# Wide products in two stages, an earlier cast in one, and unread products in the norms of a two-block transformer

## The edit

Three things change.

1. From the second turn of the 4th FFN's up projection (`up3`) and from turn 4 of the experts' (`exp_up`), and in both down projections, a weight block's high part is multiplied by the high and the low activations in one product of 512 columns; the low part by the high activations stays a product of 256 columns on the left half. The right half of the bank is then added: in the up projections ScalarE copies it out and VectorE adds, in the down projections VectorE adds both halves to `x`. In these up turns ScalarE makes the high part of the weights.
2. In the second branch (`branch_b`), ScalarE casts the unit that is four ahead, and VectorE's subtraction for it stands behind the merge of the tile instead of ahead of it.
3. At three places in every norm but the first, TensorE issues 3, 3 and 6 (or 4) products of 512 columns of the next stage's first weights into a bank whose content is overwritten.

```diff
+        h_both = h_all[:, :].rearrange("p (v k t) -> p k v t", v=2, k=KT)[:, :, :, 0:SEQ]
+        a_both = ...
+        e_both = ...
+        WIDE_FROM = {"up3": 1, "exp_up": GATES_FIRST // 2}
...
-                  + [("branch_b", n) for n in range(8)] + [("b_out", n) for n in range(LOOK)])
+                  + [("branch_b", n) for n in range(8)] + [("b_out", n) for n in range(LOOK + 1)])
...
+            def wide_turn(stage, i, last):     # ScalarE
+                for p in range(2):
+                    g = 2 * p
+                    act.wait_ge(units_done, i * 4 + FIRST[stage] + g + 1)
+                    act.wait_ge(inner_ready, i * 2 + INNER[stage] + p + 1)
+                    act.activation(right_copy(p, 0), lin[:, g, SEQ:TOK], ACT.Copy).then_inc(S("right_copied"), 1)
+                    wide_high(stage, i, g + 3, last)
+                    act.wait_ge(lin_read[g], i + READS[stage][g] + 1)
+                    act.activation(gbuf[p][:, 0:SEQ], gbuf[p][:, 0:SEQ], ACT.Silu).then_inc(S("wide_gate"), 1)
+                    wide_high(stage, i, g + 4, last)
+                    act.wait_ge(units_done, i * 4 + FIRST[stage] + g + 2)
+                    act.activation(right_copy(p, 1), lin[:, g + 1, SEQ:TOK], ACT.Copy).then_inc(S("right_copied"), 1)
...
                 if ph == "merge":              # ScalarE
+                    cast_high("branch_b", LOOK)
                     for n in range(8):
-                        cast_high(*(("branch_b", n + LOOK) if n + LOOK < 8 else ("b_out", n + LOOK - 8)))
+                        cast_high(*(("branch_b", n + LOOK + 1) if n + LOOK < 7 else ("b_out", n + LOOK - 7)))
                         act.wait_ge(S("merged"), n + 1)
...
+            def wide_pair(stage, i, p, split_unit):     # VectorE
+                g, t, since = gbuf[p][:, 0:SEQ], i * 2 + p, wide_count(stage, i, p)
+                dve.wait_ge(S("right_copied"), since * 2 + 1)
+                dve.wait_ge(units_done, i * 4 + FIRST[stage] + 2 * p + 1)
+                dve.tensor_tensor(g, lin[:, 2 * p, 0:SEQ], right_copy(p, 0), ALU.add).then_inc(lin_read[2 * p], 1)
+                split_unit(stage, i, 2 * p + 3)
+                split_unit(stage, i, 2 * p + 4)
+                if stage == "exp_up":
+                    ...
+                    link(dve.tensor_tensor(g, g, row, ALU.mult))
+                up = right_copy(p, 1)
+                dve.wait_ge(S("right_copied"), since * 2 + 2)
+                dve.tensor_tensor(up, lin[:, 2 * p + 1, 0:SEQ], up, ALU.add).then_inc(lin_read[2 * p + 1], 1)
+                ...
+                dve.tensor_tensor(g, g, up, ALU.mult).then_inc(S("wide_product"), 1)
+                ...
+                link(dve.tensor_copy(at(hi), g))
+                dve.tensor_tensor(at(lo), g, at(hi).bitcast(F32), ALU.subtract).then_inc(inner_ready, 1)
...
+                if stage in ("down3", "exp_down"):      # add_to_x, VectorE
+                    link(ins)
+                    right, xs = lin[:, b, SEQ:TOK], x[:, d, 0:SEQ]
+                    ...
...
+                    split_ahead("branch_b", 0)          # merge, VectorE
                     for n in range(8):
-                        split_ahead("branch_b", n)
-                        if n:
-                            merged_low(n - 1)
                         dve.wait_ge(units_done, FIRST["branch_b"] + n + 1)
...
                         dve.tensor_tensor(m, m, t, ALU.add).then_inc(S("merged"), 1)
-                    merged_low(7)
-                    out_stage("b_out", SEQ)
+                        split_ahead("branch_b", n + 1)
+                        merged_low(n)
+                    out_stage("b_out", SEQ, ahead=1)
...
+            def stationary_wide(b, slot, both, hi, start, stop):     # TensorE
+                out_, left = lin[:, b].rearrange("p (v t) -> p v t", v=2), lin[:, b, 0:SEQ]
+                last = len(hi) - 1
+                for n in range(len(hi)):
+                    a, low = whi[slot][:, n * P:(n + 1) * P], wlo[slot][:, n * P:(n + 1) * P]
+                    if n < last:
+                        pe.matmul(out_, a, both[n], start=start and n == 0, stop=False)
+                        pe.matmul(left, low, hi[n], start=False, stop=False)
+                    ...
...
                     pe.wait_ge(S("squares_added"), 7 + 6 * n)        # norm, TensorE
                     add_up(0, True, False)
+                    keep_busy(AFTER_NORM[ph], 3)
                     pe.wait_ge(S("last_squared"), n)
                     ins = add_up(KT - 1, False, True)
                 ins.then_inc(S("sums_done"), 1)
+                if src != "load":
+                    keep_busy(AFTER_NORM[ph], 3)
...
                 ins.then_inc(S("rstd_rows"), 1)
+                if src != "load":
+                    keep_busy(AFTER_NORM[ph], 6 if cols == TOK else 4)
+
+            def keep_busy(stage, times):
+                slot = ready(stage, 0, 0)
+                bank_free(stage, 0, 0)
+                for _ in range(times):
+                    pe.matmul(lin[:, 0], whi[slot][:, 0:P], whi[slot][:, 0:512], start=True, stop=True)
```

More of the change, by code:

```diff
@@ L408, in build_program, with right_copy, wide_count, high_count @@
         combine_rows = W(2 * EA, N_EXPERTS, SEQ)
+        h_both = h_all[:, :].rearrange("p (v k t) -> p k v t", v=2, k=KT)[:, :, :, 0:SEQ]
+        a_both = a_all[:, :].rearrange("p (v k t) -> p k v t", v=2, k=FF_TILES)[:, :, :, 0:SEQ]
+        e_both = a_all[:, 0:2 * EA].rearrange("p (v k t) -> p k v t", v=2, k=EXP_TILES)
+        WIDE_FROM = {"up3": 1, "exp_up": GATES_FIRST // 2}
+        def right_copy(p, up):
+            return std[p][:, SEQ * up:SEQ * (up + 1)]
+        WIDE_PAIRS = {"up3": 0, "exp_up": FF_TILES - 2}
+        WIDE_CASTS = {"up3": 0, "exp_up": 2 * FF_TILES - 7}
+        def wide_count(stage, i, p):
+            return i * 2 + (p - 2 * WIDE_FROM[stage] + WIDE_PAIRS[stage])
+        def high_count(stage, i, j):
+            return i * 4 + (j - 4 * WIDE_FROM[stage] - 2)
         def P_(name):
@@ L1197, in ffn, with wide_high @@
                     return
-                with act.Fori(GATES_FIRST // 2 if stage == "exp_up" else 0, COUNT[stage] // 4) as i:
-                    ffn_turn(stage, cols, i)
+                if stage in WIDE_FROM:
+                    last = COUNT[stage] // 4 - 1
+                    if stage == "up3":
+                        ffn_turn(stage, cols, 0)
+                    with act.Fori(WIDE_FROM[stage], last) as i:
+                        wide_turn(stage, i, False)
+                    wide_turn(stage, last, True)
+                    return
+                with act.Fori(0, COUNT[stage] // 4) as i:
+                    ffn_turn(stage, cols, i)
+            def wide_turn(stage, i, last):
[10 more added lines that the diff above has]
+                    act.activation(right_copy(p, 1), lin[:, g + 1, SEQ:TOK], ACT.Copy).then_inc(S("right_copied"), 1)
+            def wide_high(stage, i, j, last):
+                if last and j > 3:
+                    return
+                i, j = i + j // 4, j % 4
+                u0 = FIRST[stage] + j
+                slot, loads, _ = PLAN[stage, j]
+                act.wait_ge(raw_loaded[slot], (i + loads) * 16)
+                act.wait_ge(units_done, i * 4 + (u0 - SLOTS + 1))
+                act.activation(whi[u0 % SLOTS][:, :], raw[slot][:, :], ACT.Copy).then_inc(S("wide_high"), 1)
             def copy_modulations(n):
@@ L1456, in split @@
                     dve.wait_ge(units_done, u - SLOTS + 1)
-                if isinstance(i, int) and (stage, i * bs + j) in HIGH_MADE:
+                if stage in WIDE_FROM and (not isinstance(i, int) or high_count(stage, i, j) > 0):
+                    dve.wait_ge(S("wide_high"), high_count(stage, i, j) + WIDE_CASTS[stage])
+                elif isinstance(i, int) and (stage, i * bs + j) in HIGH_MADE:
                     dve.wait_ge(S("high_made"), HIGH_MADE[stage, i * bs + j])
@@ L1591, in experts_up @@
                 dve.wait_ge(S("comb_read"), 8)
[L1592 to L1601, removed]
+                wide_up("exp_up")
@@ new lines, in wide_up @@
+            def wide_up(stage):
+                first, last = WIDE_FROM[stage], COUNT[stage] // 4 - 1
+                with counted(dve, first, last, (own, 4 if stage == "exp_up" else 2)) as i:
+                    wide_pair(stage, i, 0, split)
+                    wide_pair(stage, i, 1, split)
+                for p in range(2):
+                    wide_pair(stage, last, p, lambda stage, i, j: split_ahead(stage, 4 * i + j - LOOK))
+            def wide_pair(stage, i, p, split_unit):
[6 more added lines that the diff above has]
+                if stage == "exp_up":
+                    row = combine_rows[:, bass.ds(i, 1), :].rearrange("p a t -> p (a t)") if not isinstance(i, int) \
+                        else combine_rows[:, i]
+                    dve.wait_ge(S("wide_gate"), since + 1)
+                    link(dve.tensor_tensor(g, g, row, ALU.mult))
```

(61 more changed lines are left out.)

## The computation

```python
def half_ffn(x, shift, scale, gate, g, w_gate, w_up, w_down):        # four of them, the 4th on 256 tokens only
    h = rmsnorm(x, g) * (1 + scale) + shift
    return x + 0.5 * gate * ((silu(h @ w_gate) * (h @ w_up)) @ w_down)   # 1024 -> 2816 -> 1024
...
    merged = (sigmoid(gate_a) * (o_a @ w_branch_a) + sigmoid(gate_b) * (o_b @ w_branch_b))   # second block
    x = x + merged @ w_out
    h2 = rms_norm(x, norm_ffn)
    x = x + hierarchical_moe(h2, ...)     # all 16 experts (1024 -> 256 -> 1024) on all tokens, weighted by "combine"
    h3 = rms_norm(x, norm_ple)
    x = x + sigmoid(h3 @ w_ple_gate) * (p @ w_ple)
```

## The kernel as it stood

| | |
|---|---|
| median of 3 runs | 2635.5 us (2628.29 to 2636.13) |
| the profiled execution, own time | 2634.92 us |
| its span in the profile | 2632.9 us |
| mean granted TensorE clock | 0.975 |
| TensorE busy (PE) | 2517.9 us, 96% |
| VectorE busy (DVE) | 1555.6 us, 59% |
| ScalarE busy (ACT) | 491.6 us, 19% |
| chain that ended last | PE 91%, DVE 5%, ACT 2% |

### One profiled run, no edit

One profiled execution on the slowest core, in us unless ns is written; L12 is line 12 of the kernel. 1 busy time (PEld: TensorE's weight loads), 2 busy tenths in 40 slices (PEclk: granted clock), 3 DMA queues, 4 the chain that ended last, 5 costly groups with the idle time before them and its releaser, 6 DMA issues.

```text
span 2632.9 us, 38472 instructions
## 1 busy us (share of the span) xinstructions
PE 2517.9 (96%) x15414; PEld 2148.5 (82%) x15414; DVE 1555.6 (59%) x2407; ACT 491.6 (19%) x1002; POOL 5.0 (0%) x12
## 2 busy tenths in 40 slices
PE   7999999999999999999999789998999999799998
PEld 5777777877777777788887659998988999799997
DVE  5444445435644443655544638877687766689976
ACT  3000001143100000211100332112256512210001
POOL 0000000000000000000000000000000000000000
PEclk9999999999999999999999999998999999899999
DMA  7544454301354545223322304555443322346553
GB/s 270 187 164 175 174 181 160 107 14 47 139 182 164 182 168 183 96 96 98 97 94 87 96 1 144 190 179 162 161 145 109 98 66 74 127 143 185 184 184 107
DMA packets 89133, 356.81 MB, mean 136 GB/s; under 512 B 9840, under 2 KB 11120, under 8 KB 79408
## 3 DMA queue, kind: packets, MB, share of 16 engines
q1 hardware_dynamic: 87120, 349.32, 39.6%
q0 software_dynamic: 848, 4.67, 0.5%
q10 hardware_dynamic: 1040, 1.05, 0.1%
HBM read 353.95 MB, written 1.05 MB: 135 GB/s over the span
## 4 chain that ended last, share of the span: by engine, by line
PE 91%; DVE 5%; ACT 2%; issue 1%; DMA 1%; SPq 0%; DVEq 0%; ACTq 0%
PE lin L1994 24%; PE lin L1995 24%; PE lin L1996 24%; PE pair L2101 2%; PE pair L2210 2%; PE lin L2237 1%; PE lin L2046 1%; PE lin L2050 1%; PE lin L2047 1%; PE pair L2597 1%; PE pair L2584 1%; PE lin L2002 1%; DVE work L1540 1%; PE lin L2004 1%; PE lin L2003 1%
## 5 line engine op out<-in xcount | busy, mean ns | idle before, releaser
L1994 PE MATMUL lin<-h_all,whi 128*128 128x256 f32 (+1 forms) x2608 | 873.8, 335 | 11.2 <-DVE wlo L1461 6.1
L1995 PE MATMUL lin<-h_all,whi 128*128 128x256 f32 (+1 forms) x2608 | 861.2, 330 | 0.0
L1996 PE MATMUL lin<-h_all,wlo 128*128 128x256 f32 (+1 forms) x2608 | 860.6, 330 | 0.0
L1461 DVE TENSOR_TENSOR wlo<-raw_all,whi 128x1024 fp32r<-128x1024 f32 (+1 forms) x525 | 631.0, 1202 | 36.0 <-ACT whi L1305 19.1
L1994 PEld LDWEIGHTS lin<-h_all,whi 128*128 128x128 f32 x2608 | 497.7, 191 | 96.9 <-issue 45.8
L1460 DVE CAST whi<-raw_all 128x1024 fp32r<-128x1024 f32 (+1 forms) x485 | 328.2, 677 | 397.8 <-PE lin L1996 356.8
L1996 PEld LDWEIGHTS lin<-h_all,wlo 128*128 128x128 f32 x2608 | 497.7, 191 | 44.8
L1995 PEld LDWEIGHTS lin<-h_all,whi 128*128 128x128 f32 x2608 | 498.3, 191 | 42.7
L1994 PE MATMUL lin<-a_all,whi 128*128 128x256 f32 (+1 forms) x1148 | 388.4, 338 | 23.8 <-DVE wlo L1461 10.9
L1995 PE MATMUL lin<-a_all,whi 128*128 128x256 f32 (+1 forms) x1148 | 384.4, 335 | 0.0
L1996 PE MATMUL lin<-a_all,wlo 128*128 128x256 f32 (+1 forms) x1148 | 383.9, 334 | 0.0
(11 more groups left out here) (334 smaller groups left out, 2055.8 us busy)
## 6 DMA issues: line engine op xcount, KB each, us to landing
raw_all<-w_up SPq DMA_DIRECT2D x176, 512.0 KB, 3.5
raw_all<-w_ada SPq DMA_DIRECT2D x64, 1024.0 KB, 4.8
raw_all<-w_down SPq DMA_DIRECT2D x64, 512.0 KB, 3.5
raw_all<-w_exp_up SPq DMA_DIRECT2D x64, 512.0 KB, 3.6
raw_all<-w_exp_down SPq DMA_DIRECT2D x32, 512.0 KB, 3.5
raw_all<-w_down SPq DMA_DIRECT2D x32, 384.0 KB, 3.1
raw_all<-w_b_qk SPq DMA_DIRECT2D x24, 512.0 KB, 3.5
raw_all<-w_b_conv SPq DMA_DIRECT2D x24, 512.0 KB, 3.4
```

What stands on the lines that cost most here:

```text
L1461: dve.tensor_tensor(wlo[s][:, 0:n], r[:, 0:n], whi[s][:, 0:n].bitcast(F32), ALU.subtract)\
L1994: pe.matmul(out_, a, hi[n], start=start and n == 0, stop=False)
L1995: pe.matmul(out_, a, lo[n], start=False, stop=False)
L1996: ins = pe.matmul(out_, b, hi[n], start=False, stop=stop and n == len(cols) - 1)
```

## Measured

Faster: a run takes 1.1% less time than it did.

| | before | after |
|---|---|---|
| median, this comparison | 2632.8 us (2628.3 to 2636.1) | 2602.9 us (2601.7 to 2605.4) |
| ratio to before | | 0.9889, 95% interval 0.9869 to 0.9908 |
| span of the profiled execution | 2632.9 us | 2600.7 us |
| mean granted TensorE clock | 0.975 | 0.986 |
| TensorE products | 15414 | 14366 |

The change gains 29.9 us by the medians, 32.2 us between the two profiled executions.

A forecast was written before the change was run, and what follows sets the result against it. TensorE was taken to bound all three places. Wide products 16, second branch 9 and norms 11 us sum to 36 us, giving 2600 us, between 2580 and 2622; faster by over 0.3% was given 0.88.

The forecast's parts named there:

- The second branch: Second branch: casting one unit earlier opens the 3.88 us chain, 8 units x 1.0 us, taken as 9 us with the clock.
- 1 for the clock: Second branch: the allowance for the clock that takes the forecast gain from 8 us to 9 us.
- The wide products: 4th FFN and experts: 345 ns per block instead of 359, 14 ns less on 1136 blocks, 16 us.
- That VectorE would not become the limit: Wide stages: VectorE, busy 59 of 66 us, gives up casts, gets two additions per pair of units, should not limit.
- The strongest way to the other side: Wide turns: weights 1 us late per pair, 20 + 24 pairs lose 44 us, time 2644 us; slower given 0.06.
- The norms: Eight norms: unread products keep 2.4 GHz, some 3 us per 512-column norm, about 1 per 256-column; 16, less delay 11 us.

## Review

### Why the prediction held in the sum and missed in its terms

The 29.9 us come from all three parts, the most from the earlier cast in the second branch, as undoing one part at a time showed: with the second branch's weights cast three units ahead as before the kernel took 2614.9 us, with all products of the wide stages at 256 columns again 2613.0, without the unread products that fill TensorE's waits in the norms 2609.5, against 2602.9 with all three. That is 11.9, 10.0 and 6.6 us, together 28.5: the parts add up within the noise. By the ratios to the kernel before, each taken in its own comparison, they are 12.1, 10.8 and 9.7 us, together 33 against 29. Each ratio is known to about 0.002 of 2632 us, some 5 us, so the order of the three is less certain than that each gains; the stretches of the traces, from the last addition of one stage to the first of the next, agree with the medians (12.9 us in the branch, 8.6 in the wide stages, 7.6 in four norms less 1.1 given back in a fifth). The forecast was 36 us, as 9 + 16 + 11. Its gain was 6 us too large, and no term had the right size. The time of 2600 us came within 3 us partly by luck: the terms erred in opposite directions, and the kernel before ran 2.7 us lower in this comparison than in the one the forecast started from.

*The second branch: mechanism right, price too low.* The second branch passes 8 units of weights, and unit followed unit at 3.88 us because ScalarE's cast waited for the merge and VectorE's subtraction for the cast. The prediction took 8 units at 1.0 us plus 1 for the clock, 9 us. The time from the first merge to the output projection went from 37.4 to 24.5 us, 12.9. It counted the difference between 3.88 and TensorE's own pace of 2.87 us per unit, but the opened chain of ScalarE and VectorE runs at 2.26, so the merges catch up with TensorE. Read from the waits it would have been closer: TensorE's wait for VectorE went from 10.9 us, 8.7 of it in one piece, to 1.2. After that long wait the first products of the output projection had run at 1.2 GHz (clock 0.50); now they run at 2.4 (clock 1.00). The stretches behind the wait (microseconds; busy time and count of PE, PEld, DVE, ACT, POOL; clock; DMA share; GB/s), first before, then after:

```profile
2260.00:2264.00 4.00, 3.65 (x17) 3.68 (x18) 3.45 (x7) 0.42 (x1) 0.00 (x0) 0.50 0.39 131
2236.00:2240.00 4.00, 2.80 (x24) 2.62 (x24) 3.77 (x7) 1.78 (x3) 0.00 (x0) 1.00 0.73 252
```

From the end of the wait to the first addition of the output projection it took 10.2 us before and 8.2 after, so the clock was worth some 2 us and the wait 9.7, where 1 and 8 had been taken. Where the remaining 1.2 us went stays open.

*The wide products: the saving was half of that forecast.* A 128 x 128 block of weights costs one product of 512 columns and one of 256 in the wide form, three of 256 before. The prediction added the spacing of 512-column products from a stage that has only such (225 ns) to that of 256-column products (119.6) and got 14 ns less per block, 16 us. Measured were 352.5 ns per block against 360 in the experts' down projection, and 8.6 us over all 1136 blocks. A wide product in turn with a narrow one is followed after some 235 ns, not 225. With the 512 columns of the experts' down projection taken from two neighbouring tiles the time per output tile stayed 11.28 us, so their layout is not the reason there; with all wide products of a unit ahead of the narrow ones it fell to 11.18, and the kernel to 2598.7 us, with intervals that overlap. So the order is at least a part of it; what the rest in the down projections is (349 ns against 345 forecast) stays open. The step that failed was to add spacings that had been measured in streams of one size. The Trainium skill, "TensorE: Matmul & The Clock Gate", section "Back-to-back issue gap", says that in a stream the spacing is set by the weight load and the product together, pipelined. That the order of the sizes matters here (11.28 against 11.18 us per tile) is in keeping with it, though the trace does not show which of the two sets the spacing. The same section's formula for isolated products, N / 2.4 + 2.5 ns, would put 512 columns at 216 ns and 256 at 109, an estimate; in the streams of this kernel 225 and 119.6 were measured, and the measurement decides.

That VectorE would not become the limit was right: in the experts' up projection it was busy 56.2 of 66 us, and TensorE had no gap in the stretch. The strongest way to the other side, weights that come 1 us late per pair of units in the wide turns, did not come about.

*The norms: right in mechanism where the clock was held, 6.6 us instead of 11.* The prediction let the unread products hold the clock in all eight norms, at 3 us for a norm on 512 columns and 1 on 256. The step that failed is that they hold it everywhere: in the changed kernel's trace they do in six. Where they did, the clock stayed at 1.00 through the norm, and four stretches (first mixer, third and 4th FFN, last gate) are 7.6 us shorter than without the products; in the latent attention's stretch the runs scatter by 2.7 us for other reasons, so nothing can be said of it. Ahead of the second FFN the clock was held too, but TensorE then waited 2.6 us for a load of modulation weights where it had waited 0.6, the clock fell there to 0.50, and the gain was given back: that stage's stretch took 292.5 us before and 292.6 after. Ahead of the second block's attention and of the experts the clock fell all the same. TensorE's instructions in the changed kernel at the norm ahead of that attention (start, duration, line, idle time ahead):

```profile
1786.62 1.05 PE L2123 MATMUL pair<-base,hwork 128*128 128x1 f32 x8 [0.68 <-DVE hwork L1613]
1787.54 0.94 PE L2157 MATMUL lin<-whi 128*128 128x512 f32 x3
1788.72 1.87 PE L2123 MATMUL pair<-base,hwork 128*128 128x1 f32 x8 [0.24 <-DVE hwork L1624]
1790.45 1.63 PE L2157 MATMUL lin<-whi 128*128 128x512 f32 x3
1791.88 2.08 PE L2143 MATMUL pair<-base,small 128*128 128x128 f32 x8
```

The first unread products take 0.94 us, the next three 1.63: the clock has fallen between. What stands ahead of it are small products of one column and a wait of 0.68 us that VectorE's additions of squares end, ahead of the first place where unread products stand. That this wait is the cause is not shown. In the kernel with all wide products of a unit ahead of the narrow ones, the same norm has the same wait and holds the clock at 1.00:

```profile
1789.72 1.05 PE L2119 MATMUL pair<-base,hwork 128*128 128x1 f32 x8 [0.69 <-DVE hwork L1613]
1790.64 0.94 PE L2153 MATMUL lin<-whi 128*128 128x512 f32 x3
1791.82 1.05 PE L2119 MATMUL pair<-base,hwork 128*128 128x1 f32 x8 [0.25 <-DVE hwork L1624]
1792.74 0.94 PE L2153 MATMUL lin<-whi 128*128 128x512 f32 x3
```

In the kernel with the second branch's old order, on the other hand, the clock falls in the first mixer's norm, with no such wait ahead of the first products:

```profile
435.01 0.95 PE L2123 MATMUL pair<-base,hwork 128*128 128x1 f32 x8
435.81 0.96 PE L2157 MATMUL lin<-whi 128*128 128x512 f32 x3
436.87 1.05 PE L2123 MATMUL pair<-base,hwork 128*128 128x1 f32 x8
437.78 1.48 PE L2157 MATMUL lin<-whi 128*128 128x512 f32 x3
```

Of the five traced kernels with the same unread products in all eight norms, the clock was held in six norms twice, and in four, five and seven once each. Only the experts' norm, where the first wait is 2.4 us, fell in every one. So holding the clock varies between traces of kernels whose norms are alike, and what decides it in the others stays open. With the products left out in the two norms ahead of the attention and the experts the stretches are 434.8 and 214.9 us against 434.6 and 214.4; between the two kernels without products there they differ by 2.3 and 1.5 us, so neither a gain nor a cost shows.

On the clock the Trainium skill says in "TensorE: Matmul & The Clock Gate", Part 1, "The HAM clock gate", that the default state is throttled, and that activity releases it. The trace agrees, with 0.50 behind the idle time of the norms before and 1.00 in six of them after; the other two fell with the products in place.

### What to carry to other kernels

Price a mixed stream of products from a mixed stream: here the spacings measured among products of one size gave 345 ns per block, and the mixed stream took 350 to 352.5. The order of the sizes within a unit is worth a run of its own. Where a long wait ends a chain of units, read that wait of the limiting engine as the price, and not the difference of two paces. Products whose result is not read paid only where they kept the clock from falling. They did so in four to seven of eight norms, so look at several executions before counting on it, and the gain is kept only if no later wait, such as that for a load, takes it back.

### What the runs showed of the hardware

A 512-column product cost 10 ns more in turn with 256-column products (235 against 225 ns, start to start), and nothing more for halves that lie apart (11.28 us per output tile either way). With the wide products of a unit ahead of its narrow ones a block took 346 to 349 ns, in turns 350 to 352.5. The same unread products in the same norms held the granted clock at 1.00 in four to seven of eight norms, from one kernel's trace to the next. The load of modulation weights ahead of the second FFN kept TensorE waiting 0.6 to 3.6 us from one kernel to the next, and the stretch around it varied from 291.5 to 298.3 us.
